# Twelve query projections moved from the first stage into the first attention items

## What was changed

The four query blocks 4 to 7 are projected in the first stage for chunks 0 and 1 only. Their units for chunks 2 to 4, twelve in all, are put among the last pooling group's steps beside the first 14 attention items, as steps `ra` (projection and square) and `rb` (sum, logarithm, exponential, multiply), `rb` one unit behind `ra`. The two lists are merged evenly by place. The projections alternate between banks 4 and 5; `rb` and the pooling steps take banks 6 and 7 in turn, where the pooling steps had 4 to 7. The four weight blocks are loaded a second time. The squares lie in a scratch of the pooling sums (`B_`), whose last use there is waited for; the logarithms lie in `xrx`. Scores of the upper heads wait for the query units of their chunk.

```diff
--- before.py
+++ after.py
@@ -116,7 +116,7 @@
             step("setup", banks=[bk.use(5)])
     step("toeplitz")
     for i in range(4, 8):
-        for c in range(NCH):
+        for c in range(EARLY):
             unit("q", i, c)
     flush()
 
@@ -203,9 +203,33 @@
             step(kind, *a)
         return kind != "th"
 
-    first = list(pool_parts(NG_GATES * NCH, (4 - NG_GATES) * NCH))
+    def query_parts():
+
+        its = [(i, c) for c in range(EARLY, NCH) for i in range(4, 8)]
+        for k in range(len(its) + 1):
+            if k < len(its):
+                yield "ra", its[k]
+            if k:
+                yield "rb", its[k - 1]
+
+    def first_step(kind, a):
+        if kind == "ra":
+            nra[0] += 1
+            step(kind, *a, banks=[bk.use(4 + nra[0] % 2)], blocks=[("q", a[0], 1)])
+            return True
+        if kind == "rb":
+            step(kind, *a, banks=[bk.rot(6, 2)])
+            return True
+        return pool_step(kind, a, lambda: bk.rot(6, 2))
+
+    nra = [0]
+
+
+    qs, ps = list(query_parts()), list(pool_parts(NG_GATES * NCH, (4 - NG_GATES) * NCH))
+    first = sorted([((k + 0.5) / len(qs), 0, p) for k, p in enumerate(qs)] + [((k + 0.5) / len(ps), 1, p) for k, p in enumerate(ps)], key=lambda e: e[0:2])
+    first = [p for _, _, p in first]
     later = list(early_parts())
-    n_one, n_two = sum(k in ("pu", "pool") for k, a in first), sum(k != "th" for k, a in later)
+    n_one, n_two = sum(k in ("pu", "pool", "ra", "rb") for k, a in first), sum(k != "th" for k, a in later)
     taken = [0]
 
     def fill(upto, parts, do):
@@ -224,7 +248,7 @@
     def fill_at(x):
 
         if x <= 2 * n_first:
-            fill(n_one * x / (2 * n_first), first, lambda k, a: pool_step(k, a, dense_bank))
+            fill(n_one * x / (2 * n_first), first, first_step)
         else:
 
             fill(n_one + (n_two - 4) * (x - 2 * n_first) / (2 * (len(items) - n_first)), later, early_step)
@@ -233,7 +257,7 @@
     scores(items[0], 1)
     for n, item in enumerate(items):
         if n == n_first:
-            fill(n_one + 1, first, lambda k, a: pool_step(k, a, dense_bank))
+            fill(n_one + 1, first, first_step)
             step("early")
             taken[0] = n_one
         if n + 1 < len(items):
@@ -349,6 +373,8 @@
         A_, B_ = (carve(928).rearrange("p (j c) -> p j c", j=2) for _ in range(2))
 
         est = arena[:, AT - 4096:AT].rearrange("p (i c) -> p i c", i=4)
+
+        sq2 = B_.rearrange("p j c -> p (j c)")[:, 0:CH].bitcast(BF16).rearrange("p (i c) -> p i c", i=2)
 
         th1 = arena[:, AT:AT + 1664].bitcast(BF16).rearrange("p (i w c) -> p i w c", i=2, w=4)
         tt = arena[:, AT + 1664:AT + 3328].rearrange("p (i w c) -> p i w c", i=2, w=2)
@@ -416,6 +442,8 @@
         st_in = sem("st_in")
         hist_sem = sem("hist_sem")
         o_state = sem("o_state")
+        sq2_done = sem("sq2_done")
+        rs2_done = sem("rs2_done")
         sc_full = sem("sc_full")
         sc_gone = sem("sc_gone")
         pt_full = sem("pt_full")
@@ -463,6 +491,7 @@
         units = [a for kind, a, banks, blocks in steps if kind == "qb"]
         items = [a for kind, a, banks, blocks in steps if kind == "pv"]
         merges = [a[0:2] for kind, a, banks, blocks in steps if kind == "br" or (kind == "br1" and a[2] == 1)]
+        later_q = [a for kind, a, banks, blocks in steps if kind == "ra"]
         early_fins = [a for kind, a, banks, blocks in steps if kind == "fin" and a[0] < EARLY]
         last_pool = [("pool",) + a for kind, a, banks, blocks in steps if kind == "pool"][-1]
 
@@ -544,6 +573,8 @@
                     e.wait_ge(halo, 20)
                     e.wait_ge(po_done, 8)
                     e.wait_ge(*full(last_pool))
+                    e.wait_ge(*gone(("ra",) + later_q[-1]))
+                    e.wait_ge(*gone(("ra",) + later_q[-2]))
                     e.dma_start(out=po, in_=pout[:, :, :, :]).then_inc(po_sent, 16)
                     for n in range(5):
                         residual(e, n)
@@ -739,6 +770,25 @@
                     e.activation(out=ds, in_=pb[b][:, 0:4 * nq], func=AF.Ln).then_inc(emptied[b], 1)
                     e.wait_ge(emptied[b], u)
                     e.activation(out=ds, in_=ds, func=AF.Exp, scale=-1.0).then_inc(rd_done, 1)
+                elif kind == "ra":
+                    b, u = banks[0]
+                    n = later_q.index(a) + 1
+                    e.wait_ge(filled[b], u)
+                    if n == 1:
+
+                        e.wait_ge(pu_mix, NG_GATES * NCH)
+                    if n > 2:
+                        e.wait_ge(*full(("rb",) + later_q[n - 3]))
+                    e.activation(out=sq2[:, n % 2, :], in_=pb[b][:, 0:CH], func=AF.Square).then_inc(sq2_done, 1)
+                elif kind == "rb":
+                    b, u = banks[0]
+                    n = later_q.index(a) + 1
+                    e.wait_ge(filled[b], u)
+                    if n > 2:
+                        e.wait_ge(*gone(("ra",) + later_q[n - 3]))
+                    e.activation(out=xrx[:, n % 2, :], in_=pb[b][:, 0:CH], func=AF.Ln, bias=EPS).then_inc(emptied[b], 1)
+                    e.wait_ge(emptied[b], u)
+                    e.activation(out=xrx[:, n % 2, :], in_=xrx[:, n % 2, :], func=AF.Exp, scale=-0.5).then_inc(rs2_done, 1)
                 elif kind == "pu":
                     it, g, j, c = a
                     b, u = banks[0]
@@ -876,6 +926,12 @@
                         e.wait_ge(*gone(("gate", "ag", 7, NCH - 1)))
                     gs = ga[:, kb * 4:(kb + 1) * 4, q0:q0 + nq]
                     e.tensor_tensor(out=gs, in0=ds.rearrange("p (r q) -> p r q", r=4), in1=gs, op=ALU.mult).then_inc(ain, 1)
+                elif kind == "rb":
+                    i, c = a
+                    n = later_q.index(a) + 1
+                    b, u = at["ra", i, c][0]
+                    e.wait_ge(rs2_done, n)
+                    e.scalar_tensor_tensor(out=qm[:, i, cols(c)], in0=pb[b][:, 0:CH], scalar=qgcol, in1=xrx[:, n % 2, :], op0=ALU.mult, op1=ALU.mult).then_inc(emptied[b], 1)
                 elif kind == "pre":
                     it, g, c = a
                     L = 432 if c < NCH - 1 else 464
@@ -1033,6 +1089,11 @@
                         e.wait_ge(*gone(("v", NT, 1)))
                     if t == NT:
                         e.wait_ge(st_in, 32)
+                    if kb == 1:
+
+                        c = min(q0 + nq - 1, NTOK - 1) // CH
+                        if c >= EARLY:
+                            e.wait_ge(*gone(("ra", 7, c)))
                     n = n_score[a]
                     if n == 1:
                         for b, u in banks:
@@ -1074,6 +1135,17 @@
                             ins = e.matmul(pb[bd][hf * 64:(hf + 1) * 64, 0:W], lhsT=ones_bf[0:nk, :], rhs=pt[0:nk, n % 4, hf, 0:W], start=False, stop=last)
                         if last:
                             ins.then_inc(filled[bd], 1)
+                elif kind == "ra":
+                    i, c = a
+                    weights(blocks)
+                    project(banks[0], blocks[0], hT, c)
+                elif kind == "rb":
+                    b, u = banks[0]
+                    if u > 1:
+                        e.wait_ge(emptied[b], u - 1)
+                    n = later_q.index(a) + 1
+                    e.wait_ge(sq2_done, n)
+                    e.matmul(pb[b][:, 0:CH], lhsT=bd_bf[:, :], rhs=sq2[:, n % 2, :], start=True, stop=True).then_inc(filled[b], 1)
                 elif kind == "pu":
                     it, g, j, c = a
                     weights(blocks)
```

## The computation

```python
h = rmsnorm(x, norm_gain)
q, k, v, ag, pu, pg, ma, mp = split(h @ w_in)          # x: 2048 prompt frames + 32 sample frames per core, D_MODEL 1024
q = rmsnorm(q.reshape(B, N, 16, 64), q_gain)           # per head of 64
k = rmsnorm(k.reshape(B, N, 4, 64), k_gain)
# attention: chunk-causal window of 128 (+ own chunk of 64), relative bias, per-head sink
p = exp(q @ k * 64**-0.5 + bias - m); out = (p / (sum(p) + exp(sink - m))) @ v
# pooling: trailing means over 2/4/8/16 frames on 4 channel groups, minus the token, then a 256x256 map per group
pool_o = einsum(mean_w(pu) - pu, pool_w) * pool_scale
a = (out * silu(ag)) @ w_attn_br
b = (pool_o * silu(pg)) @ w_pool_br
y = x + (sigmoid(ma) * a + sigmoid(mp) * b) @ w_out
```

## Where the time went without the edit

| | |
|---|---|
| median of 3 runs | 742.08 us (740.98 to 792.31) |
| the profiled execution | 742.84 us, span 741.3 us (core 5) |
| TensorE matmul busy | 666.0 us (90%) |
| ScalarE busy | 337.9 us (46%) |
| VectorE busy | 296.9 us (40%) |
| GpSimd busy | 171.3 us (23%) |
| granted clock, die 0 and die 1 | 0.983, 0.978 |

### One profiled run, no edit

How to read it: one execution, slowest core, us unless ns; L and a number is a source line. 1 busy time by engine, 2 the same in 40 slices (tenths; PEclk the granted TensorE clock), 3 DMA queues, 4 the chain that set the end, 5 groups by cost and what they waited for, 6 DMA issues and landing times.

```text
span 741.3 us, 12247 instructions; the slowest of 8 cores (730.9 to 741.3 us)
## 1 busy us (share of the span) xinstructions
PE 666.0 (90%) x3868; PEld 349.8 (47%) x3868; DVE 296.9 (40%) x466; ACT 337.9 (46%) x596; POOL 171.3 (23%) x233
## 2 busy tenths in 40 slices
PE   4778787999999999986777999999986999999998
PEld 2444444555555555542322444444443555555554
DVE  2465543330003355445778344544642211221243
ACT  4376744883333333356776775767531111111100
POOL 3000001000007867230010123222310332233310
PEclk9999978999999999998999999999998999999999
DMA  8968847112120213130012343544587455443373
GB/s 202 243 185 100 118 113 118 30 29 43 30 43 15 41 18 58 15 57 1 1 22 75 58 72 57 73 73 71 87 191 206 97 122 136 105 104 57 58 184 149
DMA packets 36270, 64.08 MB, mean 86 GB/s; under 512 B 3665, under 2 KB 18193, under 8 KB 36210
## 3 DMA queue, kind: packets, MB, share of 16 engines
q0 software_dynamic: 17552, 31.27, 27.6%
q1 hardware_dynamic: 18656, 32.05, 16.1%
q10 hardware_dynamic: 2, 0.00, 0.0%
HBM read 82.39 MB, written 12.64 MB: 128 GB/s over the span
## 4 chain that ended last, share of the span: by engine, by line
PE 66%; ACT 10%; issue 8%; DMA 7%; POOL 4%; DVE 4%; ACTq 0%; SPq 0%; DVEq 0%; POOLq 0%
PE psum L965 56%; DMA ring<-wts 3%; ACT ga L699 2%; PE psum L1044 2%; ACT arena L729 2%; PE psum L1070 2%; PE psum L1074 2%; PE psum L1021 2%; ACT ga L674 2%; DMA yT<-xrx 1%; ACT ga L701 1%; PE psum L1060 1%; DMA yT<-pw_sb 1%; POOL arena L634 1%; POOL arena L638 1%
## 5 line engine op out<-in xcount | busy, mean ns | idle before, releaser
L965 PE MATMUL psum<-hT,ring 128*128 128x416 bf16 x2000 | 382.3, 346 | 13.4 <-DVE hT L810 5.0
L965 PEld LDWEIGHTS psum<-hT,ring 128*128 128x128 bf16 x2000 | 195.0, 99 | 178.8 <-issue 35.8
L585 POOL DMA_DIRECT2D ring<-wts x116 | 63.3, 548 | 321.1 <-PE psum L965 308.4
L729 ACT ACTIVATE arena<-psum 128x1024 bf16<-128x1024 f32 (+1 forms) x70 | 65.2, 932 | 27.9 <-PE psum L1044 25.6
L788 ACT ACTIVATE arena<-psum 128x416 bf16<-128x416 f32 x48 | 24.8, 517 | 111.7 <-PE psum L965 111.6
L933 DVE SCALAR_TENSOR_TENSOR arena<-arena,psum 128x416 f32<-128x416 bf16 x48 | 28.2, 588 | 105.1 <-PE psum L965 105.1
L863 DVE TENSOR_TENSOR arena<-arena 128x1024 bf16<-128x1024 bf16 (+1 forms) x70 | 46.3, 666 | 53.3 <-ACT arena L729 38.9
L965 PE MATMUL psum<-ga,ring 128*128 128x416 bf16 x320 | 64.3, 345 | 0.0
L965 PE MATMUL psum<-gp,ring 128*128 128x416 bf16 x320 | 63.0, 340 | 0.0
L965 PE MATMUL psum<-qm,ring 128*128 128x416 bf16 x320 | 58.1, 339 | 4.3 <-DVE xrx L947 1.9
L891 DVE TENSOR_TENSOR arena<-arena 128x860 f32<-128x860 f32 (+1 forms) x20 | 21.4, 1072 | 74.0 <-ACT arena L753 67.4
(11 more groups left out here) (84 smaller groups left out, 632.8 us busy)
## 6 DMA issues: line engine op xcount, KB each, us to landing
ring<-wts POOLq DMA_DIRECT2D x116, 256.0 KB, 4.7
gp<-x SPq DMA_DIRECT2D x16, 512.0 KB, 14.1
yT<-arena SPq DMA_DIRECT2D x28, 208.0 KB, 1.9
arena<-xT SPq DMA_DIRECT2D x6, 832.0 KB, 4.3
scr<-ga SPq DMA_DIRECT2D x1, 3072.0 KB, 33.6
arena<-scr SPq DMA_DIRECT2D x4, 512.0 KB, 7.8
pw_sb<-xT SPq DMA_DIRECT2D x6, 208.0 KB, 4.5
xrx<-xT SPq DMA_DIRECT2D x6, 208.0 KB, 4.4
```

The lines of the kernel that those rows point to most:

```text
L585: e.dma_start(out=ring[:, i % RING, :], in_=wts[STORED.index((typ, j))]).then_inc(w_in[i % RING], 16)
L729: e.activation(out=praw[0:nk, n % 2, :, 0:4 * nq], in_=pb01[0:nk, :, 0:4 * nq], func=AF.Exp, scale=0.125).then_inc(sc_gone, 1)
L965: ins = e.matmul(pb[b][:, 0:CH], lhsT=wb[:, kc, :], rhs=src[:, kc, cols(c)], start=(kc == 0), stop=(kc == 7))
```

## Expected

TensorE was taken to set the pace where the units leave, no engine to be full where they arrive; 742 - 22 + 2 + 14 = 736, less about 1 for the clock, gave 735 us, range 723 to 748.

## On the chip

| | before | after |
|---|---|---|
| median of all runs | 743.86 us (740.98 to 792.31, 4 runs) | 757.99 us (756.0 to 759.0, 4 runs) |
| median without the run of 792.31 us | 742.08 us (3 runs) | 757.99 us (4 runs) |
| ratio, without that run | | 1.02, 95% interval 1.015 to 1.025 |
| core spans of the profiled execution | 730.9 to 741.3 us | 748.0 to 757.2 us |
| granted clock, die 0 and die 1 | 0.983, 0.978 | 0.969, 0.970 |

The run of 792.31 us fell into a slower state of the chip, in which runs of other kernels here fell too, so it is left out of all comparisons. The kernel became about 16 us slower. From the page of the changed kernel: the busy times of the engines, and the costliest group, whose idle time stands after the second bar.

The account below looks back on a forecast made before the run.

Parts of the forecast that it names:

- What leaves the first part of the kernel: Where the units leave: twelve fewer at about 1.83 us each save about 22 us, less 2 us more of weight waits.
- The work where the units arrive: Beside the first attention items: about 21 us more for TensorE, 19 for ScalarE, 8 for VectorE; sums 72, 68 and 61.
- The stage would grow by 14 us: First attention items: the stage goes from 70 to 70 + 14 us, TensorE and ScalarE both nearly full and feeding each other.
- The two-bank chain: First attention items: in-order TensorE stalls about 2 us more per unit, stage grows 38 us, kernel 759 us; slower-side chance 0.07.
- The pooling falls to two banks: First attention items: pooling work goes from four banks to two, named beside the stage's growth without its own size.
- The clock: Where the units arrive: granted clock, 0.91 on average, may rise with denser work, taking about 1 us off the kernel.

## Review

### Why the prediction was wrong

The prediction was 735 us, in a range of 723 to 748, and the kernel took 758 us where it had taken 742. The main cause is PSUM banks, the buffers into which matmuls write their results. The moved query units took two of the four banks of the dense work and held each through a chain of five steps, and the sums shared the other two with the pooling. TensorE stood waiting for banks beside the first 14 attention items, and that part of the kernel, called the stage below, took 103.6 us where it had taken 71.0. With the same work, each moved projection copied out of its bank at once, and all four banks used in turn, the stage took 80.5 us and the kernel 728.4 us, 0.982 times the kernel before.

1. **What leaves the first part of the kernel.** I priced a unit at 1.83 us, so 22 us less for twelve, and gave 2 us back for weight transfers: 20. It was 17.1 us. The wait for weights hardly grew (4.3 us before and 4.5 us after on core 5). The price of a unit was too high: it came from a stretch in which the granted clock was 0.89 on average. On the chain of waits of the kernel before, among the gates, forty projection matmuls of this size take 7.03 us where nothing disturbs them:

```profile
308.58 7.03 PE psum L965 x40
```

By this line the nine matmuls of a unit would take 1.58 us and twelve units 19 us (an estimate).

2. **The work where the units arrive.** I gave TensorE 21 us more, ScalarE 19 and VectorE 8. On core 5 the busy times of the stage rose by 22.5, 66.63 - 50.09 = 16.5 and 62.97 - 53.63 = 9.3 us. These terms were near. TensorE's depends on the clock: over the eight cores its busy time rose by 24.9 us in the changed kernel and by 17.5 us in the run with copies and four banks.

3. **The stage would grow by 14 us.** This step failed: it grew by 32.6. I took the 20 us of TensorE's idle time as room for the new work. But TensorE takes its steps in order, and the new steps brought waits of their own. On core 5 idle time went from 20.0 to 28.7 us: the wait for score exponentials fell from 18.3 to 4.7 us, and 14.2 us of waits for the multiply that frees a projection's bank, and 8.8 us for banks shared by sums and pooling, came in. I had compared sums of busy time by engine (72, 68 and 61 us). That no engine would be full was true, and said nothing of the order in which they had to follow one another.

4. **The two-bank chain.** I named it as the strongest way to the other side, at 2 us for every unit, a stage longer by 38 us and 759 us, and gave it a chance of 0.07. The mechanism is the one that came. That the time came so close is in part luck: the stage grew by 5 us less than that, and this was offset by the first part, which gave back 3 us less than I had counted, and by 2.6 us more in the other parts. What I lacked was a look at how far apart the two steps stand: the sum that begins to free a bank is the query step directly ahead of the projection that needs this bank. With each sum set between its own projection and the next one, and nothing else altered, all waits for that multiply vanished and the kernel took 747.2 us. With the order kept and the bank copied out at once it took 742.8 us, in spite of twelve more VectorE passes.

5. **The pooling falls to two banks.** Alone that costs next to nothing: the kernel before with its pooling steps in two banks took 743.5 us, 1.002 times as much, within its uncertainty. Sharing these two with the new sums is what costs. With the projection banks already freed early, spreading everything over four banks took the stage from 90.9 to 80.5 us. Whether four banks in turn without the early copy would do as much wasn't tried. The Trainium skill, page "PSUM — Partial Sum Buffer", section "Specifications (TRN2)", gives eight banks per partition. The steps here agree: scores have two, the sums and outputs of attention two, and four are left for all else.

6. **The clock.** I counted 1 us for a better clock with denser work. In the changed kernel it got worse: the median over the cores in the stage was 0.93 before and 0.885 after. On core 3, TensorE was busy for 0.63 of the 3.6 us that end with a bank wait, and in the 4 us behind it the granted clock was 0.61, between the upper level of 2.4 GHz (1.00) and the lower of 1.2 GHz (0.50). With copies and four banks it was 0.96 over the stage, TensorE was idle for 13.0 us in place of 28.6, and the same matmuls kept it busy for 67.5 us in place of 74.9. So 7.4 of the 23 us that free banks gave back in the stage came as shorter matmuls, and the rest as less waiting. By the page "TensorE: Matmul & The Clock Gate" of the Trainium skill, section "Part 1: The HAM clock gate", the engine is slow by default and activity releases it. The rows of core 3 agree: after 3.6 us with hardly any work the clock was down to 0.61.

7. **Could the queues of ScalarE and VectorE be the cause instead?** No. With all their moved passes kept and banks free, the stage took 80.5 us and the kernel 728.4 us; with nearly all of the passes left out and the pairs of banks kept they took 79.5 and 728.1 us.

8. **Five us from another place.** The last part of the kernel, from the first tanh to the end, took 174.2 us before and 175.2 after, but 169.2 in both runs at 728 us (copies and four banks, and the twelve projections without their normalisation). So of the gain of 14 us with free banks about 9 come from the parts that the change touches, and the other 5 from one that it does not. These too have to do with banks, but by accident: one counter gives all rotating steps their banks, and in these two runs it stands four banks further on when the last part begins. Its first steps then take only the bank that was filled longest ago of the four that the last output steps of chunks 0 and 1 hold, and come to the other three some steps later. That wait, 3.6 us before as a median over the cores, is gone, and TensorE's busy time in the last part is 166.0 us for 168.2, at a granted clock of 1.00 on every core where it had been 0.98 to 1.00. This is read from step lists and traces; no run shifted the counter alone, so it is not shown by an experiment.

### What to carry to other kernels

Idle time of an engine that works in order is room for new work only if the new steps can start at once there. Before moving work into gaps, write down for each new step which buffer it needs, which step frees that buffer, and how many steps lie between the two in that order; a bank whose release chain begins one step before its next use stalls everything behind it. Copying a result out of PSUM early, at the price of one more pass on an engine with slack, can be worth more than the pass costs: here 15 us for about 5 us of VectorE work. And where one counter hands out the banks of all steps, look at which banks every later part begins with after steps were added or taken out.

### What was not expected of the hardware

Little in the runs went against what was assumed of the engines. The coupling was stronger than expected: one TensorE wait of 3.00 us brought a wait of 3.16 us on ScalarE with it, and a granted clock of 0.61 over the 4 us behind it.
